# The last layer normalisation of an encoder trunk: row sums taken with the addition, squares and roots on ScalarE

**Profiler page.** One profiled execution on the slowest core, in us unless ns is written; L12 is line 12 of the kernel. 1 busy time (PEld: TensorE's weight loads), 2 busy tenths in 40 slices (PEclk: granted clock), 3 DMA queues, 4 the chain that ended last, 5 costly groups with the idle time before them and its releaser, 6 DMA issues.

```text
span 1758.4 us, 47922 instructions
## 1 busy us (share of the span) xinstructions
PE 1693.0 (96%) x19932; PEld 1148.8 (65%) x19933; DVE 640.6 (36%) x1302; ACT 243.6 (14%) x457; POOL 661.2 (38%) x802
## 2 busy tenths in 40 slices
PE   6999999999999999999979999999999999999993
PEld 4566467777777777777634456677777777777661
DVE  4545363333232333232364054532332332332217
ACT  0046110101110110110113112001101101101110
POOL 0300015455555555555100000555555555455530
PEclk9999999999999999999989999999999999999997
DMA  7660049999999999999762124599999999999974
GB/s 307 189 200 1 29 192 346 383 384 396 388 386 390 393 388 393 395 389 388 254 238 95 48 112 199 220 390 392 384 391 388 388 391 394 387 386 392 387 261 153
DMA packets 109031, 535.78 MB, mean 305 GB/s; under 512 B 20977, under 2 KB 23673, under 8 KB 59041
## 3 DMA queue, kind: packets, MB, share of 16 engines
q1 hardware_dynamic: 65808, 435.58, 60.8%
q0 software_dynamic: 36640, 80.81, 17.6%
q10 hardware_dynamic: 6512, 18.39, 2.8%
HBM read 502.44 MB, written 65.80 MB: 323 GB/s over the span
## 4 chain that ended last, share of the span: by engine, by line
PE 93%; DVE 4%; DMA 2%; issue 1%; ACT 0%; SPq 0%; DVEq 0%
PE ps L567 91%; DMA ring<-in_exp_w_up 2%; PE ps L843 1%; PE ps L582 1%; DVE xres L1154 1%; DVE work L1143 1%; DMA lnp<-in_ln_in_b 0%; DVE xres L1191 0%; DVE xres L1391 0%; DVE xres L1157 0%; DVE work L1259 0%; DVE xres L1335 0%; PE ps L809 0%; DVE work L1342 0%; DVE work L1145 0%
## 5 line engine op out<-in xcount | busy, mean ns | idle before, releaser
L567 PEld LDWEIGHTS ps<-work,ring 128*64 128x64 f32 x16384 | 680.9, 139 | 89.4 <-issue 83.7
L567 PE MATMUL ps<-work,ring 128*64 128x96 f32 x16384 | 704.7, 247 | 3.9 <-DMA ring<-in_exp_w_up 1.7
L567 PE MATMUL ps<-ring,work 128*96 128x512 f32 (+1 forms) x1152 | 525.2, 601 | 0.0
L1580 POOL DMA_INDIRECT xperm<-tokens,work x384 | 394.5, 1027 | 188.1 <-POOL work L1575 109.4
L567 PEld LDWEIGHTS ps<-ring,work 128*96 128x96 f32 (+1 forms) x1152 | 180.7, 166 | 249.3 <-issue 233.8
L1599 POOL DMA_INDIRECT sum<-work x128 | 189.7, 1482 | 393.0 <-DVE work L1350 309.7
L1359 DVE TENSOR_TENSOR work<-work,ps 128x192 f32<-128x192 f32 x128 | 45.3, 354 | 612.2 <-PE ps L567 488.6
L996 ACT ACTIVATE work<-ps,work 96x512 f32<-96x512 f32 x128 | 87.5, 684 | 765.5 <-PE ps L567 765.5
L1350 DVE TENSOR_SCALAR work<-ps,work 96x512 f32<-96x512 f32 x128 | 95.4, 745 | 200.9 <-PE ps L567 200.9
L567 PE MATMUL ps<-ring,xT 128*128 128x512 f32 (+1 forms) x384 | 156.6, 567 | 0.0
L567 PE MATMUL ps<-xT,ring 128*128 128x512 f32 (+3 forms) x384 | 140.5, 523 | 0.0
(11 more groups left out here) (133 smaller groups left out, 696.7 us busy)
## 6 DMA issues: line engine op xcount, KB each, us to landing
ring<-in_exp_w_gate SPq DMA_DIRECT2D x128, 1024.0 KB
ring<-in_exp_w_up SPq DMA_DIRECT2D x128, 1024.0 KB
ring<-in_exp_w_down SPq DMA_DIRECT2D x128, 1024.0 KB, 22.9
sum<-work POOLq DMA_DIRECT2D x16, 512.0 KB, 11.6
xperm<-tokens,work POOLq DMA_INDIRECT x384
ring<-in_o_w_in SPq DMA_DIRECT2D x8, 768.0 KB
tokens<-xperm POOLq DMA_DIRECT2D x8, 512.0 KB, 2.9
xperm<-sum ACTq DMA_DIRECT2D x8, 512.0 KB, 6.5
```

Source lines behind the costliest of these rows:

```text
L567: return nc.tensor.matmul(o, lhsT, rhs, start=first, stop=last)
L1580: pool.indirect_dma_start(out=xg[:, u, k, :], out_offset=None, in_=xs[l].rearrange("t (a c) -> (t a) c", a=4), in_offset=bass.IndirectOffs ...
```

**Timings so far.**

| what | value |
|---|---|
| median of 3 runs | 1760.11 us (1759.44 to 1760.61) |
| the profiled execution's own time | 1760.15 us |
| its span | 1758.4 us |
| TensorE matmul busy | 1693.0 us (96%) |
| VectorE busy | 640.6 us (36%) |
| ScalarE busy | 243.6 us (14%) |
| GpSimd busy | 661.2 us (38%) |

**Computes.**

```python
LN_EPS = 1e-5
DEEPNORM_ALPHA = (2 * DEPTH) ** 0.25          # DEPTH = 2

def layer_norm(x, g, b):
    xf = x.astype(jnp.float32)
    mu = jnp.mean(xf, axis=-1, keepdims=True)
    var = jnp.mean(jnp.square(xf - mu), axis=-1, keepdims=True)
    y = (xf - mu) * lax.rsqrt(var + LN_EPS)
    return (y * g.astype(jnp.float32) + b.astype(jnp.float32)).astype(x.dtype)

def reference(...):
    x = layer_norm(x, ln_in_g, ln_in_b)
    for i in range(DEPTH):
        mix = ...                              # attention and Fourier mixing, or spatial gating
        x = layer_norm(DEEPNORM_ALPHA * x + mix, ln_mix_g[i], ln_mix_b[i])
        ffn = moe_ffn(x, ...)                  # 64 experts, top 8, and one shared expert
        x = layer_norm(DEEPNORM_ALPHA * x + ffn, ln_ffn_g[i], ln_ffn_b[i])
    return x
```

**Modification.** The last normalisation no longer uses `norm_stats` and `norm_apply`. VectorE's addition of the odd sums also adds up each row; a small multiplication makes minus the mean. ScalarE squares the tile with minus the mean as bias and adds up the squares (the squares themselves go to `xperm` and are not read again), then takes the root of their sum over 1024 plus epsilon, which comes as a column of the constants. VectorE does the first scaling pass once the squares are taken, then the reciprocal, then the second scaling pass. The loop keeps its one step of lookahead.

```diff
-        consts = sb("consts", [P, 128 + 512 + 64 + NB + 2 + 33])
+        consts = sb("consts", [P, 128 + 512 + 64 + NB + 2 + 33 + 1])
...
+        eps = consts[:, 128 + 512 + 64 + NB + 2 + 33:128 + 512 + 64 + NB + 2 + 33 + 1]
...
+        squared, centered, rstd_done = (sem(n) for n in ("squared", "centered", "rstd_done"))
...
@@ scalar engine
             moe(1)
+            def last_spread(tt):
+
+                act.wait_ge(ln_stats, 4 * NT + tt + 1)
+                nc.scalar.activation(xperm[:, tt, :], xres[:, tt, :], ACT.Square, bias=mv[:, tt, 0:1],
+                                     accum_out=vare[:, tt:tt + 1]).then_inc(squared, 1)
+                act.wait_ge(squared, tt + 1)
+                nc.scalar.activation(std[:, tt:tt + 1], vare[:, tt:tt + 1], ACT.Sqrt, bias=eps, scale=1.0 / D).then_inc(ln_std, 1)
+
             for tt in range(NT):
-                root(4, tt)
+                last_spread(tt)
@@ vector engine
             moe(1)
 
+            def last_sum(tt):
+
+                dve.wait_ge(acc_in[tt], 32)
+                dve.wait_ge(even_sum, NT + tt + 1)
+                step.done(nc.vector.scalar_tensor_tensor(xres[:, tt, :], odd_sum(1, tt), 1.0, xres[:, tt, :], ALU.mult, ALU.add,
+                                                         accum_out=mv[:, tt, 0:1]))
+                step.wait()
+                nc.vector.tensor_scalar(mv[:, tt, 0:1], mv[:, tt, 0:1], -1.0 / D, None, ALU.mult).then_inc(ln_stats, 1)
+
+            def last_center(tt):
+
+                dve.wait_ge(ln_stats, 4 * NT + tt + 1)
+                dve.wait_ge(squared, tt + 1)
+                dve.wait_ge(lnp_in, 32 * 6)
+                nc.vector.scalar_tensor_tensor(xres[:, tt, :], xres[:, tt, :], mv[:, tt, 0:1], lnp[:, 0, :],
+                                               ALU.add, ALU.mult).then_inc(centered, 1)
+                dve.wait_ge(ln_std, 4 * NT + tt + 1)
+                nc.vector.reciprocal(rstd[:, tt:tt + 1], std[:, tt:tt + 1]).then_inc(rstd_done, 1)
+                dve.wait_ge(rstd_done, tt + 1)
+                dve.wait_ge(centered, tt + 1)
+                nc.vector.scalar_tensor_tensor(xres[:, tt, :], xres[:, tt, :], rstd[:, tt:tt + 1], lnp[:, 1, :],
+                                               ALU.mult, ALU.add).then_inc(ln_done, 1)
+
             for s in range(NT + 1):
                 if s < NT:
-                    sum_ready(1)(s)
-                    norm_stats(xres, s, ln_stats)
+                    last_sum(s)
                 if s >= 1:
-                    norm_apply(xres, s - 1, ln_std, 4 * NT + s, 5, ln_done)
+                    last_center(s - 1)
```

More of the change, by code:

```diff
@@ L1649, in constants @@
     p = np.arange(P)
-    c = np.zeros((P, 128 + 512 + 64 + NB + 2 + 33), np.float32)
+    c = np.zeros((P, 128 + 512 + 64 + NB + 2 + 33 + 1), np.float32)
+    c[:, 128 + 512 + 64 + NB + 2 + 33] = LN_EPS
     c[:, 0:128] = np.eye(P)
```

**Estimate beforehand.** VectorE alone was taken to bound the last normalisation: 1.45 + three tiles of 4.1 + 0.3 stall + 2.75 = 16.8 us instead of 21.94, 5.1 us less. Forecast 1755.0 us, between 1753.8 and 1757.0.

**Effect.** Run time stayed within half a per cent, down by 0.33%.

| what | before | after |
|---|---|---|
| median of 6 runs each | 1759.87 us (1758.76 to 1760.61) | 1753.95 us (1753.53 to 1754.39) |
| span of the profiled execution | 1758.4 us | 1752.2 us |
| last normalisation, first addition to the end of the last scaling | 21.94 us | 16.33 us |
| from there to the end of the span | 3.09 us | 3.05 us |

The ratio of the times is 0.9967, with a 95% interval of 0.9957 to 0.9977. That is 5.9 us less, and the interval reaches from about 4.0 to 7.6 us. The last normalisation runs from 1732.82 to 1749.15 us in the trace after, and is 5.61 us shorter.

What follows compares the result with a forecast made beforehand.

Steps and rivals of the forecast that it cites:

- VectorE bounds the stage: Last normalisation, after TensorE's last matmul: nothing but VectorE sets the time, busy 21.39 of 21.94 us.
- A tile needs 4.1 us: VectorE per tile, last normalisation: sum 1.3, mean 0.15, first scaling 1.3, reciprocal 0.1, second scaling 1.25; before 5.45 us.
- Sum and mean of tile 0 take 1.45, the last scaling 2.75: VectorE at the two ends of the last normalisation: 1.45 us to start, 2.75 us for the last scaling.
- Tile 0 may stall some 0.3 us, by its squares and perhaps a table load: Only tile 0 may stall, 0.3 us, while squares and perhaps a 1.28 us load run beside next sum and first scaling.
- Squares take 1.3 to 1.4 us with their accumulator: ScalarE, each tile of 1024 elements: squares about 1.3 to 1.4 us, with the root 1.6, well under 4.1.
- The odd tiles land early enough: Odd tiles arrive in time for VectorE's sum of tile 1, then at about 1734.9 us.
- The store behind it stays: Store of the last tile, from the last normalisation's end to the span's end: 3.1 us, unchanged.
- The strongest way to slower: ScalarE squares at 1.99 us, table reloads for each square and root: 5.0 us a tile, end near 1761; slower's chance 0.03.

**Why the prediction was right.**

Forecast were 1755.0 us, between 1753.8 and 1757.0, and faster by over 0.2% with a chance of 0.86. Measured were 1753.95 us against 1759.87, a ratio of 0.9967 (0.9957 to 0.9977). The mechanism held; most of the sizes leaned to one side, so that the time lies only 0.15 us above the lower end of the range. Of the 1.05 us below the forecast about 0.5 are terms of the sum (16.33 us for the stage, forecast 16.8), 0.2 are the median of the kernel before (1760.11 in the three runs known then, 1759.87 in six), and 0.3 are open.

The main cause of the outcome is that in the last normalisation, which VectorE alone sets the pace of, the statistics are no longer VectorE's work. One tile takes VectorE 3.97 us instead of 5.45, and the stage 16.33 us instead of 21.94. With only the squares put back on VectorE and all the rest of the change left in, a tile took 5.25 us, the stage 21.10 us and the kernel 1758.54 us: 4.6 us of the gain were gone, and the interval of the ratio to the kernel before (0.9985 to 1.0004) includes 1. With the row sums moved to ScalarE as well, 5.1 us of the gain stayed (1754.77 us), so the row sum in the addition does not carry it.

Point by point:

- "VectorE bounds the stage": held, before and after. It was busy 21.39 of 21.94 us before and 15.77 of 16.33 us after. With ScalarE's squares taken twice, ScalarE had 4.96 us more work and the stage grew by 1.37 us only.
- "A tile needs 4.1 us": mis-sized; it is 3.97. The addition with a row sum was put at the 1.28 us of a scaling pass with a wait behind it, 1.3 and 0.15; it took 1.22 us like the plain addition, and from its start to the next pass 1.37. The second scaling was counted at 1.25, and the next instruction started 1.20 us after it. Three tiles make 0.4 us.
- "Sum and mean of tile 0 take 1.45, the last scaling 2.75": they took 1.34 and 2.67, 0.2 us less together.
- "Tile 0 may stall some 0.3 us, by its squares and perhaps a table load": held in kind, and a little larger. Tile 0's round took 4.39 us where the later ones took 3.97, so 0.42. With the table loaded before the loop the round took 4.05 (1734.16 to 1738.21), so 0.34 of it is the load of 1.28 us, and the 0.08 left is the first scaling, which started 0.18 us after the mean behind tile 0's squares and not 0.11; before the change the load lay at 1729.98, ahead of the wait for the first statistics, and cost nothing.
- "Squares take 1.3 to 1.4 us with their accumulator": they took 1.25 from their start to the end of the accumulator read, and the root 0.29 instead of the 0.20 before. From tile 1 on neither shows in the time, as ScalarE has slack; at tile 0 both stand in the wait of the point before.
- "The odd tiles land early enough": held in the changed kernel, whose second addition starts at 1734.16 with no wait, but the margin seems thin: that is 1.34 us into the stage, and with the row sums on ScalarE as well, the second addition waited 0.29 us for its transfer, until 1.51 us into the stage.
- "The store behind it stays": held, 3.05 us against 3.09.
- The strongest way to slower, squares at 1.99 us and a table load before each square and each root, did not come about: squares took 1.14 us, and there was one load in the whole stage.

The terms sum up to 16.8 us forecast and 16.33 measured (1.34 + 4.39 + 3.97 + 3.96 + 2.67). The stage gives 5.6 of the 5.9 us between the medians. The other 0.3 us are left open: the stage began at 1733.37 before and at 1732.82 after, but its start lay anywhere from 1732.13 to 1733.95 in the six traces of this case, with the same work ahead of it, and the interval of the ratio is far wider than 0.3 us. In all six the stage began 16.02 us after the start of the last group of matmuls (1717.35 before, 1716.80 after), so this scatter arises ahead of the last normalisation.

**What to carry to other kernels.**

In a stage with nothing on TensorE, list the instructions of the engine that never waits, from start to start, and ask of each pass whether an idle engine can take it or another pass can do it on the way. Here 1.6 us of statistics for each tile became 0.11 us, since the row sum rode on an addition that the next step had to wait for anyway, and ScalarE, busy 0.81 of 21.94 us before, took the squares. The first tile of such a pipeline pays for the longer way between the engines, as there is little to hide it there; look at it for a table load that used to run during a wait and now stands between two dependent steps.

**What the runs showed of the hardware that was not expected.**

- A row sum on VectorE's addition of two tiles costs about nothing where the next step waits for the sum's tile anyway. The pass took 1.22 us with it and 1.22 without; the separate read of the accumulator (0.08 us) began before the pass had ended, and the next step started 1.26 us after the addition's start, against 1.25 before. Where the next step doesn't depend on the addition, it isn't free: with the row sums on ScalarE the scaling of another tile started 1.14 us after the plain addition, against 1.37 us behind the addition with its row sum and the mean.
- ScalarE's contiguous squares over 1024 elements took 1.14 us, the permuting copy of as many elements 1.99 us: a price taken from that copy would have been 0.85 us too high for each tile. The function is not what sets them apart, as the contiguous copy of the variant with the row sums on ScalarE took 1.04 to 1.06 us.
- The root with a column as its bias took 294 ns, and the one without (before) 203 ns. The Trainium skill, page "ScalarE: Activation LUTs", section "What ACT_TABLE_LOAD costs", says that each operand of one value for each partition adds about 93 ns; the trace agrees with 91.
- The table load cost its own 1.28 us and no more: the accumulator read ended at 1735.52, the load ran from 1735.53 to 1736.81, and the root started at 1736.83. The Trainium skill, page "ScalarE: Activation LUTs", section "What ACT_TABLE_LOAD costs", counts a drain of about 1.38 us beside the load for every switch; the trace differs, with 1.31 us in all from the end of the accumulator read to the root, and here the trace decides.
